# Delta decays with a constant triangle as the stationary operand, g moving in two fp32r parts, head columns and taps read in place, loops written out

## What was changed

- The triangle is now the stationary operand of the decay products, as a constant in fp32r (`strict_masks`, made once). The moving operand is the other triangle times g. g is split into two fp32r parts, a rounded one and the rest, so each tile has two such products for each direction, each with two chunks (256 columns) moving. Before, each tile had four fp32 products with 128 columns, which the trace lists as two passes each. The four mask products of a tile, 128 columns each, become one with 512 columns.
- GpSimd makes two `g_masked` parts per tile, and per head the two parts of g.
- The copies `head_columns` and `head_taps` are gone; columns and taps are read where they lie, and GpSimd no longer waits for the previous head's last result.
- The hardware loops over heads, attention rounds, and tiles of the up and down projections become straight code.

```diff
-        col = sb("head_columns", [P, NK, NCH, 2])
-        taps = sb("head_taps", [P, 3, TAPS])
-        gl = sb("g_masked", [P, 2, 4, P])
+        g_part = sb("g_parts", [P, 2, NCH, 2], F32R)
+        mask = sb("strict_masks", [P, 2, P], F32R)
+        gl = sb("g_masked", [P, 2, 2, 4, P], F32R)
...
-            with eng.Fori(0, HEADS - 1) as h:
+            for h in range(0, HEADS - 1):
                 body(h, True)
             body(HEADS - 1, False)
...
-                for n in range(4):
-                    o, di = bank[4 + bt % 2][:, n * P:(n + 1) * P], n % 2
-                    pe.matmul(o, core.id_b[:, :], core.neg_b[:, di, :], start=True, stop=False)
-                    mm = pe.matmul(o, gl[:, bt % 2, n, :], mats[:, (C_GE, C_LE)[di], :], start=False, stop=True)
+                o = bank[4 + bt % 2][:, :].rearrange("p (c d n) -> p c d n", c=2, d=2)
+                pe.matmul(o, core.id_b[:, :], core.neg_b[:, :, :].unsqueeze(1).broadcast_to([P, 2, 2, P]), start=True,
+                          stop=False, skip_group_check=True)
+                for di in range(2):
+                    for v in range(2):
+                        g = gl[:, bt % 2, v, :, :].rearrange("p (c d) n -> p c d n", c=2)[:, :, di, :]
+                        mm = pe.matmul(o[:, :, di, :], mask[:, di, :], g, start=False, stop=(di == 1 and v == 1),
+                                       skip_group_check=True)
                 mm.then_inc(dps.sem, 1)
...
-            fin.wait(pool, h * 2)
-            pool.sem_inc(turns, 1)
-            pool.tensor_copy(col[:, :, :, :], per_head[:, bass.ds(h, 1), :, :, :].rearrange(
-                "p a k c d -> p (a k) c d")).then_inc(colc.sem, 1)
-
             def masked_g(bt):
 
-                dps.wait(pool, h * 5 + bt - 1)
-                if bt == 0:
-                    colc.wait(pool, h + 1)
+                dps.wait(pool, h * 5 + max(bt - 1, 0))
                 pool.sem_inc(turns, 1)
-                pool.tensor_tensor(gl[:, bt % 2, :, :].rearrange("p (c d) n -> p c d n", c=2),
-                                   mats[:, C_LT:C_LT + 2, :].unsqueeze(1).broadcast_to([P, 2, 2, P]),
-                                   col[:, K_G, 2 * bt:2 * bt + 2, :].unsqueeze(3).broadcast_to([P, 2, 2, P]),
-                                   ALU.mult).then_inc(gld.sem, 1)
+                for v in range(2):
+                    ins = pool.tensor_tensor(gl[:, bt % 2, v, :, :].rearrange("p (c d) n -> p c d n", c=2),
+                                             mats[:, C_GE:C_GE + 2, :].unsqueeze(1).broadcast_to([P, 2, 2, P]),
+                                             g_part[:, v, 2 * bt:2 * bt + 2, :].bitcast(F32).unsqueeze(3).broadcast_to([P, 2, 2, P]),
+                                             ALU.mult)
+                ins.then_inc(gld.sem, 1)
...
+            pool.tensor_copy(g_part[:, 0, :, :], per_head[:, h, K_G, :, :]).then_inc(g_split, 1)
+            pool.wait_ge(g_split, 2 * h + 1)
+            pool.tensor_tensor(g_part[:, 1, :, :], per_head[:, h, K_G, :, :], g_part[:, 0, :, :].bitcast(F32),
+                               ALU.subtract).then_inc(g_split, 1)
+            pool.wait_ge(g_split, 2 * h + 2)
             for bt in range(2):
                 masked_g(bt)
```

More of the change, by code:

```diff
@@ L60 @@
 NVEC = V_DT + 2 * HEADS
-C_ID, C_ONE, C_ROT, C_LT, C_GT, C_LE, C_GE, C_NEGLT, C_NEGGT = range(9)
+C_ID, C_ONE, C_ROT, C_LT, C_GT, C_GE, C_LE, C_NEGLT, C_NEGGT = range(9)
 C_LEVEL = 9
@@ L74, in constants @@
             rot[base + d, base + 32 + d] = 1.0
-    mats = [r == c, r >= 0, rot, c < r, c > r, c <= r, c >= r, NEG * (c < r), NEG * (c > r)]
+    mats = [r == c, r >= 0, rot, c < r, c > r, c >= r, c <= r, NEG * (c < r), NEG * (c > r)]
     for level in range(LEVELS):
@@ L679, in rounds @@
             for g in range(KV_HEADS):
-                with eng.Fori(0, GROUPS // 2) as i:
+                for i in range(0, GROUPS // 2):
                     body(g, i + g * (GROUPS // 2))
@@ L1234, in delta_net @@
         orec, onr, fin = C("o_rec"), C("o_normed_made"), C("y_made")
-        colc, tapc, padz, bfd = C("columns"), C("taps"), C("pad_zeroed"), C("b_with_i")
+        padz, bfd = C("pad_zeroed"), C("b_with_i")
         bld, unit = C("b_rest"), C("x_and_y_units")
@@ L1239, in delta_net @@
         ystored, turns = core.sem("dn_y_stored"), core.sem("dn_pool_turns")
+        g_split, mask_made = core.sem("dn_g_split"), core.sem("dn_mask_made")
         id_made, decays_out = core.sem("dn_identity_made"), core.sem("dn_decays_out")
@@ L1521, in prologue @@
                 d_tensor(pe)
+                pe.wait_ge(mask_made, 1)
             def body(h, fill):
@@ L1618, in act_body @@
             otd.wait(act, h * 2)
-            colc.wait(act, h + 1)
             for s in range(NCH):
@@ L1623, in act_body @@
                     xrd.wait(act, h * 20 + 2 * s + di + 1)
-                    act.activation(rv[:, di, 1, :], bank[di][:, 0:P], ACT.Copy, scale=col[:, K_BETA_REST, c, di:di + 1])
+                    act.activation(rv[:, di, 1, :], bank[di][:, 0:P], ACT.Copy, scale=per_head[:, h, K_BETA_REST, c, di:di + 1])
                     act.activation(rv[:, di, 2, :], bank[di][:, 0:P], ACT.Copy,
-                                   scale=col[:, K_BETA, c, di:di + 1]).then_inc(vd.sem, 1)
+                                   scale=per_head[:, h, K_BETA, c, di:di + 1]).then_inc(vd.sem, 1)
                 if fill:
@@ L1640, in scalar @@
         def scalar(act):
+            act.activation(mask[:, :, :], mats[:, C_LT:C_LT + 2, :], ACT.Copy).then_inc(mask_made, 1)
             for c in (evac, sil, sqd, stdc, tka, kqc, dct, bhd, xev, yac, ed, vd, osq, gts):
@@ L1649, in prologue @@
                 d_scalar_last(act)
+                act.wait_ge(decays_out, 2 * NK)
             heads(act, prologue, lambda h, fill: act_body(act, h, fill))
@@ L1660, in dve_conv, with tap @@
                     padz.wait(dve, hn + 1)
-                    tapc.wait(dve, hn + 1)
                     yfd.wait(dve, hn * 5)
-                    ins = dve.tensor_scalar(dst, src[:, 0:n], taps[:, tile_at(tile), 0:1], None, ALU.mult)
+                    ins = dve.tensor_scalar(dst, src[:, 0:n], tap(hn, tile, 0), None, ALU.mult)
                 else:
                     cvs.wait(dve, hn * 15 + tile * 5 + j)
-                    ins = dve.scalar_tensor_tensor(out=dst, in0=src[:, j:j + n], scalar=taps[:, tile_at(tile), j:j + 1],
+                    ins = dve.scalar_tensor_tensor(out=dst, in0=src[:, j:j + n], scalar=tap(hn, tile, j),
                                                    in1=dst, op0=ALU.mult, op1=ALU.add)
                 ins.then_inc(cvs.sem, 1)
-        def tile_at(tile):
-            return {T_Q: 0, T_K: 1, T_V: 2}[tile]
+        def tap(hn, tile, j):
+            at = V_CONVD + (hn * 3 + {T_Q: 0, T_K: 1, T_V: 2}[tile]) * TAPS + j
+            return vec[:, at:at + 1]
         def dve_step(dve, hn, s, part):
@@ L1715, in dve_chain @@
                     dve.scalar_tensor_tensor(out=rv[:, di, 0, :], in0=bank[di][:, 0:P],
-                                             scalar=col[:, K_NEG_EG, cs[di], di:di + 1], in1=kv_tok[:, NCH + cs[di], :],
+                                             scalar=per_head[:, h, K_NEG_EG, cs[di], di:di + 1], in1=kv_tok[:, NCH + cs[di], :],
                                              op0=ALU.mult, op1=ALU.add).then_inc(rdy.sem, 1)
@@ L1725, in dve_chain @@
                         dve.scalar_tensor_tensor(out=state[:, di, (s + 1) % 2, :], in0=state[:, di, s % 2, :],
-                                                 scalar=col[:, K_TOTAL, c, di:di + 1], in1=bank[2 + di][:, 2 * P:3 * P],
+                                                 scalar=per_head[:, h, K_TOTAL, c, di:di + 1], in1=bank[2 + di][:, 2 * P:3 * P],
                                                  op0=ALU.mult, op1=ALU.add).then_inc(stt.sem, 1)
@@ L1734, in dve_chain @@
                                 dve.wait_ge(ystored, h * 16 + 16)
-                            dve.tensor_scalar(o_acc[:, c, :], bank[2 + di][:, 0:P], col[:, K_EG, c, di:di + 1], None,
+                            dve.tensor_scalar(o_acc[:, c, :], bank[2 + di][:, 0:P], per_head[:, h, K_EG, c, di:di + 1], None,
                                               ALU.mult).then_inc(o1.sem, 1)
@@ L1739, in dve_chain @@
                         dve.scalar_tensor_tensor(out=o_acc[:, c, :], in0=bank[2 + di][:, 0:P],
-                                                 scalar=col[:, K_EG, c, di:di + 1], in1=o_acc[:, c, :], op0=ALU.mult,
+                                                 scalar=per_head[:, h, K_EG, c, di:di + 1], in1=o_acc[:, c, :], op0=ALU.mult,
                                                  op1=ALU.add).then_inc(o1.sem, 1)
@@ L1755, in dve_body @@
                                 bank[(0, 1, 2, 3, 0)[g]][:, :]).then_inc(tkd.sem, 1)
-            colc.wait(dve, h + 1)
             for bt in range(BT):
@@ L1765, in dve_body @@
```

(30 more changed lines are left out.)

## The computation

```python
gc = jnp.cumsum(to_chunks(g), axis=-1)
incl = idx[:, None] >= idx[None, :]
strict = idx[:, None] > idx[None, :]
diff = gc[..., :, None] - gc[..., None, :]
decay = jnp.where(incl, jnp.exp(jnp.where(incl, diff, 0.0)), 0.0)
kk = jnp.einsum('nbhid,nbhjd->nbhij', kc, kc)
a_mat = jnp.where(strict, bc[..., :, None] * kk * decay, 0.0)
...
qk = jnp.einsum('nbhid,nbhjd->nbhij', qc, kc) * decay
```

## The kernel as it stood

| what | before |
|---|---|
| time, median of 3 runs | 2860.36 us (2855.83 to 2861.57) |
| the profiled execution's own time | 2848.99 us |
| its span | 2847.0 us |
| TensorE (PE) busy | 2589.5 us, 91% |
| VectorE (DVE) busy | 1394.8 us, 49% |
| ScalarE (ACT) busy | 900.6 us, 32% |
| GpSimd (POOL) busy | 914.9 us, 32% |
| TensorE busy in the up projection, 2131.3 to 2174.8 us | 43.50 of 43.50 us |

### One profiled run, no edit

The page is one execution under the profiler, slowest core; times in us unless marked ns, Lnnn a source line. Parts: engine busy times, 40 slices in busy tenths (PEclk is TensorE's granted clock), DMA queues, the critical chain, the costliest instruction groups (busy, mean ns, idle before and its releaser), DMA issues. The chain is left out here.

```text
span 2847.0 us, 44495 instructions
## 1 busy us (share of the span) xinstructions
PE 2589.5 (91%) x16258; PEld 2136.9 (75%) x16258; DVE 1394.8 (49%) x2124; ACT 900.6 (32%) x1855; POOL 914.9 (32%) x625
## 2 busy tenths in 40 slices
PE   3899998798998989898989898799989999998999
PEld 2667777687777777787868687688768888886887
DVE  5684565112445464545454554325685545455242
ACT  3222444100254545455464636210131211212010
POOL 2443787222132322323131313033542333332121
PEclk9999999899799999999999998899999999999999
DMA  6222121322000000000000100132341111112443
GB/s 224 76 74 75 74 82 74 97 81 96 15 17 23 16 23 16 23 16 31 9 31 8 39 1 24 52 94 99 122 147 52 49 46 52 44 44 76 130 132 96
DMA packets 51431, 176.69 MB, mean 62 GB/s; under 512 B 5328, under 2 KB 13776, under 8 KB 49872
## 3 DMA queue, kind: packets, MB, share of 16 engines
q1 hardware_dynamic: 48976, 170.24, 18.5%
q10 hardware_dynamic: 2304, 4.20, 0.4%
HBM read 148.20 MB, written 20.97 MB: 59 GB/s over the span
## 5 line engine op out<-in xcount | busy, mean ns | idle before, releaser
L201 PE MATMUL late_ps<-h_hi,late_w_hi 128*128 128x512 f32 x816 | 318.8, 391 | 7.9 <-ACTq L127 5.2
L202 PE MATMUL late_ps<-h_lo,late_w_hi 128*128 128x512 f32 x816 | 318.0, 390 | 0.0
L203 PE MATMUL late_ps<-h_hi,late_w_lo 128*128 128x512 f32 x816 | 318.0, 390 | 0.0
L184 POOL CAST late_w_hi<-late_w_raw 128x1024 fp32r<-128x1024 f32 x76 | 79.4, 1045 | 556.1 <-PE late_ps L203 395.4
L2240 DVE TENSOR_SCALAR ffn_u<-ffn_pad,vectors 128x1024 f32<-128x1024 f32 x44 | 105.4, 2396 | 206.1 <-ACT ffn_pad L2154 206.1
L1282 PE MATMUL dn_bank<-h_hi,dn_w_hi 128*128 128x512 f32 (+1 forms) x512 | 192.7, 376 | 7.5 <-issue 7.5
L1282 PE MATMUL dn_bank<-h_hi,dn_w_lo 128*128 128x512 f32 (+1 forms) x512 | 192.7, 376 | 0.0
L1282 PE MATMUL dn_bank<-h_lo,dn_w_hi 128*128 128x512 f32 (+1 forms) x512 | 192.5, 376 | 0.0
L191 POOL TENSOR_TENSOR late_w_lo<-late_w_raw,late_w_hi 128x1024 fp32r<-128x1024 f32 x76 | 184.8, 2432 | 6.1
L201 PEld LDWEIGHTS late_ps<-h_hi,late_w_hi 128*128 128x128 f32 x816 | 153.5, 188 | 40.8 <-issue 8.9
L202 PEld LDWEIGHTS late_ps<-h_lo,late_w_hi 128*128 128x128 f32 x816 | 153.6, 188 | 32.2 <-issue 0.2
(11 more groups left out here) (355 smaller groups left out, 6718.9 us busy)
## 6 DMA issues: line engine op xcount, KB each, us to landing
late_w_raw<-in_w_up SPq DMA_DIRECT2D x44, 512.0 KB, 3.5
down_w_raw<-in_w_down SPq DMA_DIRECT2D x32, 704.0 KB, 4.3
late_w_ada<-in_w_ada SPq DMA_DIRECT2D x8, 2048.0 KB, 9.6
dn_w_raw<-in_w_dn SPq DMA_DIRECT2D x32, 512.0 KB, 3.7
w_ada<-in_w_ada SPq DMA_DIRECT2D x8, 1024.0 KB, 10.8
at_w_raw<-in_w_mg_at SPq DMA_DIRECT2D x16, 512.0 KB, 4.3
late_w_raw<-in_w_mg_dn SPq DMA_DIRECT2D x16, 512.0 KB, 4.0
late_w_raw<-in_w_out SPq DMA_DIRECT2D x16, 512.0 KB, 3.6
```

Source lines behind the costliest of these rows:

```text
L184: pool.tensor_copy(self.hi[j][:, :, :], self.raw[j][:, :, :]).then_inc(self.hi_made, 1)
L201: pe.matmul(out, self.hi[j][:, k, :], xh, start=(k == 0), stop=False)
L202: pe.matmul(out, self.hi[j][:, k, :], xl, start=False, stop=False)
L203: mm = pe.matmul(out, self.lo[j][:, k, :], xh, start=False, stop=(k == self.kt - 1))
```

## Forecast, written ahead of the run

The prediction took TensorE, 91% busy, to bound the kernel: 2860 us less 12 us for the turns of the loop over heads and 2 us for the attention's turns gives 2846 us, with a range of 2837 to 2858 us.

## Measured

Run time went up by 0.59%.

The changed kernel takes 2876.39 us (median of 4 runs, 2874.09 to 2877.04); the kernel before took 2859.45 us beside it. The ratio is 1.0059, with a 95% interval of 1.0042 to 1.0077: slower by 0.6%, some 17 us. The profiled execution took 2876.39 us, the median of its kernel; that of the kernel before took 2848.99 us, 10 us under its median, so some 10 us of what the two traces differ by are not the change's.

What follows compares the result with a forecast made beforehand.

Steps and rivals of the forecast that it cites:

- The turn from head to head: Start of heads 1 to 7: about 1.8 us of each turn is the loop; straight code returns some 12 us.
- The decays even: Decay tiles: the last comes some 0.6 us later and is 0.65 us shorter, so about zero per head.
- The change reaches the end only where TensorE stands still or does less: Whole kernel: TensorE, 91% busy, is the bound, so only its idle time or reduced work changes the total.
- The first two masked tiles: Start of each head's decays: GpSimd makes these masked g products earlier, in its idle time, at no cost.
- The attention's turns: Attention loop: its few turns, written out, may give 2 us.
- The projections' loops: Up and down projections: written-out loops give nothing; TensorE is busy without a gap through the up projection.
- The rival that the prediction named: Issue wait stays as code fetch; tiles 2 and 4 lose 1.02 us each in 8 heads, 16 us; slower: chance 0.08.

Runs made afterwards that it cites:

- the last two runs: The changed kernel with the k sums widened to 128 columns, 2870.42 us; the same with unread products in the decays' gaps too, 2841.71 us.

## Looking back

### Why the prediction was wrong

Main cause: the change makes TensorE run longer at its low clock, in work that the change does not touch. Each head runs through transposes, decays (five tiles), the triangular inverse and the chain of chunks, and then turns to the next head. In the traces the inverse took 13.3 us more over all heads and the chains 18.0 us, against 11.1 us that the written-out loops gave back. GpSimd now makes two masked products per decay tile (2.04 us in place of 1.02), while TensorE's own products of a tile got shorter (0.70 in place of 1.34 us). In the decays of head 2 TensorE was busy 13.13 of 16.10 us before and 10.04 of 16.60 us after. Behind that, the inverse starts at a granted clock of 0.54, and its 513 products take 33.9 us in place of 31.6. With products that nobody reads put into those gaps, and nothing else changed, the kernel took 2850.7 us in place of 2876.4; the inverse ran at the full clock in 31.5 us in every head, and the decays were no shorter (135.7 us in all, 135.9 without). That is more than the 17 us that the change lost. The second masked product is not alone in making the gaps: with one per tile (the second part of g left out) the kernel took 2837.6 us, but the inverse still took 32.6 to 34.0 us.

What decides in which head the clock falls was not isolated. With the loops alone written out, in the kernel before, the inverse took 33.0 us at 0.95 in four heads and 31.5 us at 1.00 in four, behind decays that were alike.

The Trainium skill describes a like pattern in "TensorE: Matmul & The Clock Gate", section "HAM oscillation — how this bites in real kernels": after a long wait for a transfer, the next group of products starts at the slow clock. The trace agrees in that start, 0.54 in the first 6.7 us of the inverse and 1.00 with the gaps filled, but not in the wait: here it is several waits for GpSimd with products between them, none over 2.3 us in heads 1 to 7.

Point by point:

- The turn from head to head, 12 us back by written-out loops: right. Transposes and turn fell by 11.1 us over all heads, and with the loops alone written out, in the kernel before, it took 2845.2 us against 2856.3.
- The decays even (the last tile some 0.6 us later and 0.65 us shorter): nearly right for heads 1 to 7, 0.5 us more in the mean (16.05 to 16.6 us in head 2). The last tile of head 2 starts 1.2 us later and is 0.6 us shorter, so the delay was mis-sized. The load of the exponential's table, 1.28 us, was not seen; it moves from the head of the loop to in front of the first exponential, and with the loops alone written out the decays took 0.4 us a head more. Nor was head 0, where the doubled products are not made ahead and the decays went from 16.0 to 19.6 us.
- "The change reaches the end only where TensorE stands still or does less": this is the step that failed. It took the speed of all other products as given, and put what the clock costs at nothing. The forecast priced TensorE's wait for GpSimd at one decay tile (0.53 us before) and found that nothing is lost in the phase itself. But two waits of 2 us in place of shorter ones, with less work between them, are paid for again behind the phase: 13.3 us in the inverse over 8 heads.
- "The first two masked tiles move ahead into GpSimd's idle time, where they cost nothing": wrong. There they run beside VectorE's convolutions for the next head, 1.75 us each in place of 1.0, and the convolutions 1.76 in place of 1.30; TensorE's wait for these grew from 13.8 to 20.7 us. With the products put back behind the previous head's result, that wait was 14.3 us and the chains got 7.7 us back; the decays then lost 14.5 us, since GpSimd came too late, and the time stayed at 2874.4 us. The Trainium skill states in "SBUF — State Buffer", section "Who interferes with whom", that a VectorE instruction with two SBUF inputs contends with a GpSimd instruction that reads SBUF. The convolutions have two such inputs, and the trace agrees.
- The chain, in which no loss was forecast, took 18.0 us more. Beside the contention it is the clock in one step. Behind the ten sums of squares of k for the next head, each of which moves a single column, the clock fell to 0.73 in heads 0 to 6, for the 6.3 us that follow. With 128 columns in the same sums and the same 2.3 us it stayed at 1.00, and the chains took 13.6 us less; but the decays then took 15.0 us more, and the kernel 2870.4 us, which is not clear of the changed kernel's spread. The kernel before has the same sums without the fall in heads 1 to 6, and with the loops alone written out five of the seven heads have it and two have not (chains of 74.9 to 75.5 us and of 73.3 to 73.5). So the single-column sums have a part in the fall, but what decides in which kernel and head it comes was not isolated.
- The attention's turns, 2 us: nothing in these two traces, 222.7 us in both. In the six other traces, all with these loops written out, the same stretch takes 219.1 to 223.9 us, so a gain of 2 us can't be told from its spread. The projections' loops gave nothing, as forecast: everything behind the delta rule takes 1016 us in both.
- The rival that the prediction named, 2877 us (the wait at the head's start stays, and the second masked product delays each head's decays by 2 us with nothing given back): the measured time is 2876.4, but not for that reason, so the nearness is luck. That wait fell from 12.8 to 2.1 us, and the decays took 7.1 us more in all, not 16.

With both the gaps filled and the sums widened the changed kernel took 2841.7 us, ratio 0.9933 to the kernel before (0.9917 to 0.9950). That is below the 2846 us of the forecast, with the clock held in the inverse and in that step of the chain; the contention is still in it (the wait for the convolutions is 19.6 us).

### What to carry to other kernels

Where TensorE's work is made shorter and another engine's longer in the same stage, look at the granted clock of the stage behind it, not only at the length of the stage itself: a phase as long as before can leave the engine at half speed for the next one. Before work is moved into an engine's idle time, see what its neighbours do at that time. Cheap unread products in gaps that can't be closed tell in one run whether the clock is the cause, and may even be worth keeping. Look at every stage in that run: a mend in one place can move the low stretch to another.

### What the runs showed of the hardware that was not expected

- TensorE busy by the profile does not mean a held clock: the sums with one moving column fill their 2.2 us (2.20 busy), at the full clock, and the 6.3 us behind them ran at 0.73 in the changed kernel. Widened to 128 columns, they took 2.3 us and what came behind stayed at 1.00.
- More work made the kernel faster: 200 more products, which nobody reads, and 25.7 us less.
- The low stretches move about. With the sums widened alone the chains gained 13.6 us, and the decays lost 15.0 us at a clock of 0.80 (head 4), so that this mend by itself brought nothing clear of the spread (2870.4 against 2876.4 us).
- The kernel before, unchanged, varies with the clock from one execution to the next: beside the last two runs it took from 2848.9 us at a mean granted clock of 0.962 to 2865.5 us at 0.953.
